# SSD outputs: three arrays summed by accumulating identity products on TensorE while they are transposed, in place of two VectorE additions

## The diff under test

The two additions on VectorE and the buffer `yt` go. The scaled products are written into `t0` or `tmp` (which is free by then) in turn, and each of the six blocks of `turn` becomes three accumulated f32 matmuls: a 128x128 block of the first scaled product, of the second, and of `ytok` as the weights, the identity as the moving operand. TensorE waits for `t1` instead of `a1`; the load of chunk c+2 waits for the end of the turn of chunk c instead of `a1`; the scaling of chunk c waits for the turn of chunk c-2.

```diff
-        dve_y, dve_n = Steps(s.sem("dve_y"), "t0 t1 a0 a1 yg"), ...
+        dve_y, dve_n = Steps(s.sem("dve_y"), "t0 t1 yg"), ...
+        scaled = (t0, tmp)
 # sync
-                    sp.wait_ge(dve_y.sem, dve_y.at("a1", c))
+                    sp.wait_ge(pe_t, c + 1)
                     load(c + 2)
 # tensor
-                pe.wait_ge(dve_y.sem, dve_y.at("a1", c))
+                pe.wait_ge(dve_y.sem, dve_y.at("t1", c))
                 if c:
                     pe.wait_ge(dve_y.sem, dve_y.at("yg", c - 1))
                 for n in range(NX):
-                    last = pe.transpose(turn[...], yt[:, n * P:(n + 1) * P], ident[:])
+                    terms = (scaled[c % 2][:, 0], scaled[c % 2][:, 1], ytok[:, c % 2])
+                    for j, term in enumerate(terms):
+                        last = pe.matmul(turn[...], term[:, n * P:(n + 1) * P], ident[:],
+                                         start=j == 0, stop=j == len(terms) - 1)
                 last.then_inc(pe_t, 1)
 # vector
             def sums(c):
                 dve.wait_ge(pe_o, c + 1)
+                if c >= 2:
+                    dve.wait_ge(pe_t, c - 1)
                 for r in range(2):
-                    if c and r == 0:
-                        dve.wait_ge(dve_y.sem, dve_y.at("a1", c - 1))
-                    dve_y.done(dve.tensor_tensor(heads(t0[:, r]), ..., ALU.mult), f"t{r}")
-                at("t1")
-                dve_y.done(dve.tensor_tensor(t0[:, 0], t0[:, 0], t0[:, 1], ALU.add), "a0")
-                at("a0")
-                if c:
-                    dve.wait_ge(pe_t, c)
-                dve_y.done(dve.tensor_tensor(yt[:], t0[:, 0], ytok[:, c % 2], ALU.add), "a1")
+                    dve_y.done(dve.tensor_tensor(heads(scaled[c % 2][:, r]), ..., ALU.mult), f"t{r}")
```

More of the change, by code:

```diff
@@ L1806, in mixer_outputs @@
         ct, z, sz = s.sb("ct", [P, 2, NB, P]), s.sb("z", [P, 2, NX, P]), s.sb("sz", [P, 2, NX, P])
-        t0, yt, ytok = s.sb("t0", [P, 2, D_C]), s.sb("yt", [P, D_C]), s.sb("ytok", [P, 2, D_C])
+        t0, ytok = s.sb("t0", [P, 2, D_C]), s.sb("ytok", [P, 2, D_C])
         yg, sq, yn = s.sb("yg", [P, 2, NX, P]), s.sb("sq", [P, NX, P]), s.sb("yn", [P, 2, NX, P])
@@ L1816, in mixer_outputs @@
         act_z, act_s = s.sem("act_z"), Steps(s.sem("act_s"), "sq root")
-        dve_y, dve_n = Steps(s.sem("dve_y"), "t0 t1 a0 a1 yg"), Steps(s.sem("dve_n"), "inv yn0")
+        dve_y, dve_n = Steps(s.sem("dve_y"), "t0 t1 yg"), Steps(s.sem("dve_n"), "inv yn0")
         pool_n = s.sem("pool_n")
@@ L1905, in _ @@
                 for n in range(NX):
-                    last = pe.transpose(turn[:, n // 4, n % 4 * P:(n % 4 + 1) * P], yt[:, n * P:(n + 1) * P], ident[:])
+                    terms = (scaled[c % 2][:, 0], scaled[c % 2][:, 1], ytok[:, c % 2])
+                    for j, term in enumerate(terms):
+                        last = pe.matmul(turn[:, n // 4, n % 4 * P:(n % 4 + 1) * P], term[:, n * P:(n + 1) * P], ident[:],
+                                         start=j == 0, stop=j == len(terms) - 1)
                 last.then_inc(pe_t, 1)
@@ L1967, in sums @@
             def sums(c):
-                at = lambda n: dve.wait_ge(dve_y.sem, dve_y.at(n, c))
                 dve.wait_ge(pe_o, c + 1)
+                if c >= 2:
+                    dve.wait_ge(pe_t, c - 1)
                 flat = off[:].rearrange("p a b -> p (a b)")
                 for r in range(2):
-                    if c and r == 0:
-                        dve.wait_ge(dve_y.sem, dve_y.at("a1", c - 1))
-                    dve_y.done(dve.tensor_tensor(heads(t0[:, r]), heads(flat[:, r * D_C:(r + 1) * D_C]),
+                    dve_y.done(dve.tensor_tensor(heads(scaled[c % 2][:, r]), heads(flat[:, r * D_C:(r + 1) * D_C]),
                                                  ea[:, c, HC * r:HC * (r + 1)].unsqueeze(2).broadcast_to([P, HC, HD]), ALU.mult), f"t{r}")
-                at("t1")
-                dve_y.done(dve.tensor_tensor(t0[:, 0], t0[:, 0], t0[:, 1], ALU.add), "a0")
-                at("a0")
-                if c:
-                    dve.wait_ge(pe_t, c)
-                dve_y.done(dve.tensor_tensor(yt[:], t0[:, 0], ytok[:, c % 2], ALU.add), "a1")
             dve.wait_ge(fin_turned, 1)
```

## The computation

```python
y = d_skip[:, None] * xh
for d, dt_raw in enumerate((dt_f, dt_b)):
    ...
    # in ssd_chunked:
    y_off = jnp.einsum('bclhn,bchpn,bhcl->bclhp', cc, s_prev, jnp.exp(acs))
    yd = (y_diag + y_off)
    y = y + orient(yd)
yg = y.reshape(bsz, t, D_C) * jax.nn.silu(z.astype(F32))
yn = yg * lax.rsqrt(jnp.mean(yg * yg, axis=-1, keepdims=True) + RMS_EPS) * norm_g
```

## The kernel as it stood

| | before |
|---|---|
| time, median of 3 runs | 4578.97 us (4578.45 to 4580.89) |
| the profiled execution: its own time | 4585.06 us |
| the profiled execution: span | 4583.3 us |
| TensorE busy in the whole span | 4100.5 us (89%) |
| VectorE busy in the whole span | 2569.4 us (56%) |
| granted TensorE clock, mean of the span | 0.94 |
| the six-block transpositions, first and last start | 2299.6 and 2388.3 us |

### Its profile

How to read it: one execution, slowest core, us unless ns; L and a number is a source line. 1 busy time by engine, 2 the same in 40 slices (tenths; PEclk the granted TensorE clock), 3 DMA queues, 4 the chain that set the end, 5 groups by cost and what they waited for, 6 DMA issues and landing times. The chain is left out here.

```text
span 4583.3 us, 90341 instructions
## 1 busy us (share of the span) xinstructions
PE 4100.5 (89%) x39644; PEld 3423.8 (75%) x39644; DVE 2569.4 (56%) x3058; ACT 1888.6 (41%) x2358; POOL 484.7 (11%) x393
## 2 busy tenths in 40 slices
PE   7999999999957888899769995679999999999994
PEld 4899999999955566788558884657777777777773
DVE  3211244444454455566663765477666666677668
ACT  2111234333324455333333442145555555555556
POOL 1110011111110111101010000001100010001104
PEclk8999999999978999899879997589999999999997
DMA  9553333333346675433247663358988888888986
GB/s 320 191 191 104 88 112 105 117 113 104 102 132 197 221 238 175 129 96 102 90 146 257 245 216 147 141 177 295 300 296 291 292 290 301 293 295 299 301 306 254
DMA packets 598915, 924.32 MB, mean 202 GB/s; under 512 B 155680, under 2 KB 365180, under 8 KB 573420
## 3 DMA queue, kind: packets, MB, share of 16 engines
q1 hardware_dynamic: 560744, 847.42, 54.7%
q0 software_dynamic: 9360, 38.80, 3.3%
q10 hardware_dynamic: 28420, 32.33, 2.3%
HBM read 781.82 MB, written 136.60 MB: 200 GB/s over the span
## 5 line engine op out<-in xcount | busy, mean ns | idle before, releaser
L3261 DVE TENSOR_TENSOR ex_lo<-moe_raw,ex_hi 128x2048 fp32r<-128x2048 f32 x384 | 898.1, 2340 | 420.1 <-ACT ex_hi L3198 420.0
L3198 ACT ACTIVATE ex_hi<-moe_raw 128x2048 fp32r<-128x2048 f32 x384 | 735.7, 1916 | 600.8 <-PE ex_bank L3139 369.9
L881 PE MATMUL proj_acc<-proj_hH,feat_wH 128*128 128x384 f32 x2016 | 685.2, 340 | 10.7 <-DMA rf_up<-in_rw_up 7.4
L881 PE MATMUL proj_acc<-proj_hH,feat_wL 128*128 128x384 f32 x2016 | 676.0, 335 | 0.0
L881 PE MATMUL proj_acc<-proj_hL,feat_wH 128*128 128x384 f32 x2016 | 675.7, 335 | 0.0
L847 DVE TENSOR_TENSOR feat_wL<-proj_raw,feat_wH 128x1024 fp32r<-128x1024 f32 (+1 forms) x84 | 122.2, 1455 | 515.5 <-ACT feat_wH L812 515.4
L881 PEld LDWEIGHTS proj_acc<-proj_hH,feat_wH 128*128 128x128 f32 x2016 | 379.8, 188 | 16.7 <-DMA rf_up<-in_rw_up 7.8
L881 PEld LDWEIGHTS proj_acc<-proj_hL,feat_wH 128*128 128x128 f32 x2016 | 379.9, 188 | 0.0
L881 PEld LDWEIGHTS proj_acc<-proj_hH,feat_wL 128*128 128x128 f32 x2016 | 379.7, 188 | 0.0
L3139 PE MATMUL ex_bank<-ex_hi,ex_xH 128*128 128x512 f32 x1024 | 330.6, 404 | 25.0 <-DVE ex_lo L3261 23.3
L812 ACT ACTIVATE feat_wH<-proj_raw 128x1024 fp32r<-128x1024 f32 (+1 forms) x84 | 87.7, 1043 | 570.7 <-PE proj_acc L881 562.1
(11 more groups left out here) (532 smaller groups left out, 7027.7 us busy)
## 6 DMA issues: line engine op xcount, KB each, us to landing
moe_raw<-in_w_gate SPq DMA_DIRECT2D x256, 512.0 KB, 8.4
moe_raw<-in_w_up SPq DMA_DIRECT2D x256, 512.0 KB, 10.3
moe_raw<-in_w_down SPq DMA_DIRECT2D x256, 512.0 KB, 8.3
md_slab<-in_w_mod SPq DMA_DIRECT2D x64, 1024.0 KB, 5.4
op_wr<-in_w_out SPq DMA_DIRECT2D x96, 512.0 KB, 6.0
proj_raw<-in_w_in SPq DMA_DIRECT2D x82, 512.0 KB, 3.9
hid_ring<-in_w_mod SPq DMA_DIRECT2D x32, 1024.0 KB, 6.7
scratch_FEAT<-feat_out ACTq DMA_DIRECT2D x43, 576.0 KB
```

Source lines behind the costliest of these rows:

```text
L881: last = pe.matmul(acc[n % 2][:, g, 0:SEG], a[:, part, t, :], b[:, k, cols], start=k == 0 and j == 0, stop=k == KT - 1 and j == 2)
L3198: act.activation(hi[:, n % NS], raw[:, n % NRAW], ACT.Copy).then_inc(hi_made, 1)
L3261: dve.tensor_tensor(lo[:, n % NS], raw[:, n % NRAW], hi[:, n % NS], ALU.subtract).then_inc(lo_made, 1)
```

## On the chip

The changed kernel takes 4593.78 us (median of 15 runs, 4582.14 to 4609.46) beside 4580.89 us for the kernel before (15 runs, 4574.75 to 4589.84). The profiled execution took 4593.45 us.

What follows compares the result with a forecast made beforehand. It took a stage of about 100 us, with in-order TensorE busiest, as bound; +4 us first chunk, about +2.5 in each of five middle, nothing in two late, +3 last: some 19 us, giving 4598 us, range 4586 to 4612.

Steps and rivals of the forecast that it cites:

- Which engine was busier: In a stage of about 100 us, TensorE, working strictly in order, is the busiest engine and VectorE is close behind.
- The return: Without two VectorE additions of 0.96 us per chunk, at most about 2 us per chunk, some 10 us in all, come back.
- The price of the turn: On TensorE a turn takes about 4.5 us, 3.6 us more; over nine chunks 33 us, up to 65 us when slow.
- What of it shows: Over the stage's nine chunks, part of the 33 to 65 us of added TensorE work hides; some 19 us shows.
- The first term: First chunk of the stage: +4 us.
- The middle term: Five middle chunks of the stage: about +2.5 us in each.
- The two late chunks: Two late chunks: about nothing, as the longer turn hides behind the other mixer's pieces that hold VectorE.
- The last stretch: Last chunk of the stage: +3 us, with a turn up to 8.8 us long, 7.2 us more.
- the sign: Whole kernel: slower, chance 0.84; within 0.2%, 0.13; faster, 0.03.
- The clock: In the stage, a busier TensorE should be held more often at its quick pace; no separate size given.
- The other side: VectorE's order sets the period in most chunks; 1.9 us return in each, longer turns hide: about 4569 us; faster has 0.03.

## Afterwards

### Why the prediction was right, and which terms were off

**The main cause.** The loss is the added TensorE work: 18 f32 products per chunk in place of six transpositions, on the engine that works in order and, with them, sets the pace of the stage. With the added work alone, both additions kept, the kernel took 4608.63 us, 22.9 us more (16 to 29) than the 4585.32 us before. With the additions taken out and the short turn kept it took 4575.06 us, 10.1 us less (6 to 14). Within these intervals the two make the loss of 11 us (ratio 1.0024, 1.0016 to 1.0032). The predicted mechanism, a costly turn against a small return, held; the forecast loss of some 19 us was too large.

**Which engine was busier.** The prediction began by calling TensorE the busiest engine of the stage with VectorE close behind. It was the other way round, if narrowly: VectorE was busy for 77.4 us and TensorE for 75.7 us (77.2 and 74.1 us in a second trace). Only with the change does TensorE lead, with 97.8 us against 60.4 us.

**The return.** The prediction said that without the additions at most about 2 us per chunk, some 10 us in all, can come back. Right: taking out the additions alone gave 10.1 us, and TensorE's idle time before the turns fell from 13.8 to 5.7 us.

**The price of the turn.** The prediction priced a turn at about 4.5 us, 3.6 us more than before, which makes 33 us over nine chunks at the quick pace. Nearly right. Seven of the nine turns took 4.02 to 4.12 us, at the quick clock; the seventh took 5.65 us and the last 7.2 us, partly at the slow clock. From the start of a turn to what follows it on TensorE, without idle time, the nine turns grew from about 9 to 41 us. With two more products per block on top of the change, 24 us of work, the kernel took 4620.8 us, 24.8 us above the changed kernel: the price per product is the one that the mean of squares had shown.

**What of it shows.** The prediction netted the 33 us down, stretch by stretch, to some 19 us. This netting is the step that was off, and it was too high. The stage by stretches, two traces of each kernel, in us (from the starts of the rows, so up to 0.1 us off the windows that are cut at tenths):

| stretch | before | changed | forecast | measured, means |
|---|---|---|---|---|
| first state product to second turn | 18.1, 18.1 | 13.7, 13.7 | +4 | -4.4 |
| second to seventh turn (five chunks) | 53.1, 50.8 | 58.2, 58.2 | +12.5 | +6.3 |
| seventh to ninth turn | 24.6, 24.1 | 24.7, 24.7 | 0 | +0.4 |
| ninth turn to last store | 10.5, 10.5 | 15.7, 15.7 | +3 | +5.2 |
| sum | 106.3, 103.5 | 112.4, 112.4 | +19 | +7.5 |

The first term had the wrong sign: it put the return at next to nothing there. Up to the second turn two waits for the additions went (3.9 us), and the first two state products ran faster (2.98 and 2.77 us in place of 4.29 and 4.64 us), which outweighs a first turn longer by 2.8 us. The faster first state product precedes all changed work, and the second traces repeat it (3.03 against 4.33 us); why the clock rose earlier there is open. The middle term was half as large as forecast. TensorE had been idle for 30.6 us of the stage, and only 14.6 us of that remained; I had counted a part of the additions' wait as return, but no filling of the other gaps.

The two late chunks came out at nothing, as forecast, but only in part because the longer turns hid. With the additions kept, the two turns there were longer by 7.6 us and the stretch by 3.5 us (27.8 us against 24.6 and 24.1 us): about half was hidden. Taking out the additions with the short turn shortened the stretch by 2.5 us, to 21.8 us, and this return paid for most of what showed. The last stretch showed 5.2 us, as the last turn ran mostly at the slow clock. With the additions kept, the granted clock of that stretch was 0.88 in place of 0.61, and it was longer by only 2.8 us (13.3 us).

The forecast by stretches was thus too high by 12 us in sum. That 4593.78 us still lies inside the range owes something to the range's width, 4586 to 4612 us; the sign rests on the price of the turn, which was read from a row of the right shape.

**The clock.** The prediction said that a busier TensorE should also be held more often at its quick pace. Right, and worth more than was counted. The granted clock of the stage rose from 0.79 (0.83 in the second trace) to 0.91 (in both), and TensorE was busy for 97.8 of 112.4 us where it had been busy for 75.7 of 106.3 us. The state products and means of squares, untouched by the diff, took 8.5 us less busy time (5.9 us by the second traces); 1.3 us of that is the first state product, which the change cannot have sped up by its own work. The Trainium skill, page "TensorE: Matmul & The Clock Gate", section "What's actually happening", says that the throttled state is the default and that activity releases it. The traces agree in that the granted clock was higher where TensorE was less idle, 0.91 with 14.6 us of idleness and 0.79 with 30.6 us.

**The other side.** The prediction's strongest rival was that VectorE's order sets the period, so that the additions' time comes back and the longer turns hide, with about 4569 us. Its first half came true, 10.1 us by the run with the additions out. Its second half did not: beside that run, the changed kernel's longer turns cost 10.3 us in the five middle chunks (58.2 against 47.9 us) and 21.1 us in the whole stage. TensorE is busy for 55.7 of 58.3 us in those five chunks.

**What stays open.** The traces put 6 to 9 us of the loss in the stage, the timing says 11 us (7 to 15) in all. The two agree within their spread; whether some of it lies behind the stage is not known.

### What to carry to other kernels

Moving a sum from VectorE into TensorE's accumulation pays only where TensorE has the time: price the turn by an f32 product of the same shape, not by the transposition it replaces. Here one f32 product of 128x128 took 0.22 us (4.02 us for 18) and one transposition 0.12 us (0.72 us for six), so three products per block made a turn more than five times as long, against 1.9 us of additions. To net such a trade, go stretch by stretch and ask how much idle time of the engine that gets the new work it can fill, and what the granted clock does then; each half run by itself tells gain from price. A stretch that comes out at nothing need not have hidden the new work: here two late chunks lost 2.9 us to it beside the run with the short turn, and had gained 2.5 us from the additions.

### What the runs showed of the hardware

Where TensorE was fuller, work that had not changed took less time: the state products' 108 instructions went from 38.6 to 31.0 us busy as the granted clock of the stage rose from 0.79 to 0.91, and in the second traces from 36.7 to 31.1 us as it rose from 0.83 to 0.91. After 4.15 us of idleness the last turn began its second to fifth block 1.28 us apart at a granted clock of 0.50 (2388.9 to 2394.2 us), and in the first turn, at a granted clock of 1.00 (2297.1 to 2301.2 us), blocks began 0.67 us apart: these are the two levels of the clock, 1.2 and 2.4 GHz. Within the last turn the clock rose only at the fifth block.

One f32 product is recorded as two matmul instructions with two weight loads, and 18 of them took 4.02 us at the quick clock. The Trainium skill, page "FP8 and Floating Point Precision", section "TensorE Precision Notes", says that a true f32 product takes four passes through the array; an estimate from that page, four passes of 128 columns at 2.4 GHz, is 0.213 us, and the trace has 0.223 us. Only the duration agrees; the four passes themselves are not seen in the two recorded instructions.
